# A two-layer decoder trunk on eight cores: load order at the start, separate zero fills, and two buffers for the merge phase's normalized input

## The edit

At the start one tile of x is loaded instead of four; the other three are requested after the first rotary table. The weight loads of a mixer's first phase go in another order. The zero fills cover only the columns that no load writes, and have buffer records of their own; the sign changes of the rotated weights move to where they are first used. In the merge phase XNT has two buffers, and the normalization of tile t+1 is emitted before gate block 4 of tile t. The convolution phase's end offset is raised to 32768 bytes to make room.

```diff
-        for t in range(NT):
-            sch.dma("sp", XRES[:, :, tsl(t)], xT_v[:, :, tsl(t)], writes=[bX[c][t] for c in range(KC)],
-                    reads=([bX[0][t - 1]] if t > 0 else []))
+        x_loaded = [False]
+        def load_x_tiles(t0, t1):
+            for t in range(t0, t1):
+                sch.dma("sp", XRES[:, :, tsl(t)], xT_v[:, :, tsl(t)], writes=[bX[c][t] for c in range(KC)],
+                        reads=([bX[0][t - 1]] if t > 0 else []))
+        load_x_tiles(0, 1)
...
# w1_load(l): called at the first mixer's start, and for layer 1 at the start of the first feed-forward
+            bWKZ = Buf()
-            wload(WINB, win_v[:, :, 1536:2208], bWINB)
-            memset("dve", WKR, 0.0, [bWKR])
-            memset("dve", WKRROT, 0.0, [bWKRROT])
+            memset("dve", WKR[:, :, 0:64], 0.0, [bWKZ])
+            memset("dve", WKRROT[:, :, 0:64], 0.0, [bWKZ])
             wload(WKR[:, :, 64:96], kview(wkr[l]), bWKR)
             wload(WKRROT[:, :, 64:96], kview(wkr_rot[l]), bWKRROT)
+            wload(WINB, win_v[:, :, 1536:2208], bWINB)
...
-            ts("dve", WKRROT[:, :, 64:80], WKRROT[:, :, 64:80], -1.0, ALU.mult, reads=[], writes=[bWKRROT])
...
# mixer(l), first phase
-            memset("dve", WQROT, 0.0, [bWQROT])
+            bWQZ = Buf()
+            memset("dve", WQROT[:, :, :, 0:64], 0.0, [bWQZ])
             wload(WQ, kview(w_uq[l]), bWQ)
             for c in range(3):
                 wload(WQROT[:, c, :, 64:96], ..., bWQROT)
-            ts("dve", WQROT[:, :, :, 64:80], WQROT[:, :, :, 64:80], -1.0, ALU.mult, reads=[], writes=[bWQROT])
...
             rope_pass(0)
+            if not x_loaded[0]:
+                load_x_tiles(1, NT)
+                x_loaded[0] = True
             emit_xn(0, l * 8, XNTS[0], bXNTS[0], SQ2, bSQ2, RS2, bRS2, 7)
             for t in range(NT):
...
+                if t == 0:
+                    ts("dve", WKRROT[:, :, 64:80], WKRROT[:, :, 64:80], -1.0, ALU.mult, reads=[], writes=[bWKRROT])
...
+            ts("dve", WQROT[:, :, :, 64:80], WQROT[:, :, :, 64:80], -1.0, ALU.mult, reads=[], writes=[bWQROT])
             sch.barrier()
...
# convolution phase
-            p3_end = al.off
+            p3_end = max(al.off, 32768)
...
# merge phase
-            XNT = al.get([KC, TT], BF16)
+            XNTS = [al.get([KC, TT], BF16) for _ in range(2)]
...
+            emit_xn(0, l * 8, XNTS[0], bXNTS[0], SQ, bSQ, RS, bRS, 7)
             for t in range(NT):
-                emit_xn(t, l * 8, XNT, bXNT, SQ, bSQ, RS, bRS, 7)
+                XNT, bXNT = XNTS[t % 2], bXNTS[t % 2]
                 for j in range(KC):
+                    if j == 4 and t + 1 < NT:
+                        emit_xn(t + 1, l * 8, XNTS[(t + 1) % 2], bXNTS[(t + 1) % 2], SQ, bSQ, RS, bRS, 7)
```

More of the change, by code:

```diff
@@ L364, in w1_load @@
                 wload(WKVV[:, c, :].rearrange("p (h e) -> p h e", e=64), ukv[:, c, :, 64:128], bWKVV)
-            ts("dve", WKRROT[:, :, 64:80], WKRROT[:, :, 64:80], -1.0, ALU.mult, reads=[], writes=[bWKRROT])
-            w1state[l] = (WINB, WKR, WKRROT, WKVK, WKVV, bWINB, bWKR, bWKRROT, bWKVK, bWKVV)
+            w1state[l] = (WINB, WKR, WKRROT, WKVK, WKVV, bWINB, bWKR, bWKRROT, bWKVK, bWKVV, bWKZ)
         def mixer(l):
@@ L371, in mixer @@
                 w1_load(l)
-            (WINB, WKR, WKRROT, WKVK, WKVV, bWINB, bWKR, bWKRROT, bWKVK, bWKVV) = w1state[l]
+            (WINB, WKR, WKRROT, WKVK, WKVV, bWINB, bWKR, bWKRROT, bWKVK, bWKVV, bWKZ) = w1state[l]
             al = Alloc()
@@ L448, in mixer @@
                     cp("dve", CF32[:, oc, :], PS[bk][:], reads=[bPS[bk]], writes=[bCF32[oc]])
+                if t == 0:
+                    ts("dve", WKRROT[:, :, 64:80], WKRROT[:, :, 64:80], -1.0, ALU.mult, reads=[], writes=[bWKRROT])
                 for k in range(KC):
                     mm(PS[4][0:96, :], WKR[:, k, :], XNT[:, k, :], k == 0, k == KC - 1,
-                       reads=[bWKR, bXNT[k]], writes=[bPS[4]])
+                       reads=[bWKR, bWKZ, bXNT[k]], writes=[bPS[4]])
                 for k in range(KC):
                     mm(PS[5][0:96, :], WKRROT[:, k, :], XNT[:, k, :], k == 0, k == KC - 1,
-                       reads=[bWKRROT, bXNT[k]], writes=[bPS[5]])
+                       reads=[bWKRROT, bWKZ, bXNT[k]], writes=[bPS[5]])
                 if t + 1 < NT:
@@ L521, in qproj @@
                     mm(PS[br][0:96, :], WQROT[:, k, h, :], CQN[:, k, tsl(qt)], k == 0, k == 2,
-                       reads=[bWQROT, bCQN[k][qt]], writes=[bPS[br]])
+                       reads=[bWQROT, bWQZ, bCQN[k][qt]], writes=[bPS[br]])
                 cp("act", Q[0:64, h, :], PS[bq][0:64, :], reads=[bPS[bq]], writes=[bQ[h]])
@@ L661, in mixer @@
             assert al.off <= p3_end, al.off
-            bXNT = [Buf() for _ in range(KC)]
+            bXNTS = [[Buf() for _ in range(KC)] for _ in range(2)]
             bMERGED = [Buf() for _ in range(KC)]
@@ L841, in ffn @@
                     c0 += G
+        if not do_mixer:
+            load_x_tiles(1, NT)
+            x_loaded[0] = True
         for l in layers:
```

## What the kernel has to compute

```python
# D_MODEL=1024, SEQ=2048, BATCH=8, DEPTH=2, N_HEADS=8, QK_NOPE=64, QK_ROPE=32, Q_LORA=384, KV_LORA=256
def token_mixer(xn, cos, sin, ...):
    b_g, c_g, u, c_q, c_kv, k_r, g_conv, g_mla = jnp.split(xn @ w_in, offsets, axis=-1)
    y_conv = (b_g * causal_short_conv(c_g * u, conv_w)) @ w_conv_out
    q = (rmsnorm(c_q, q_norm) @ w_uq).reshape(b, s, N_HEADS, QK_NOPE + QK_ROPE)   # rope on the last 32
    kv = (rmsnorm(c_kv, kv_norm) @ w_ukv).reshape(b, s, N_HEADS, QK_NOPE + V_HEAD)
    k_pe = apply_rope(k_r, cos, sin)                                              # shared by the heads
    y_mla = causal_block_attention(q_full, k_full, v).reshape(b, s, -1) @ w_mla_out
    merged = jax.nn.sigmoid(g_conv) * y_conv + jax.nn.sigmoid(g_mla) * y_mla
    return merged @ w_o

def reference(x, ...):
    for l in range(DEPTH):
        x = x + token_mixer(rmsnorm(x, attn_norm[l]), ...)
        hn = rmsnorm(x, ffn_norm[l])
        x = x + (swiglu(hn, ...) if l % 2 == 0 else moe_swiglu(hn, ...))          # 8 experts, top 2
    return rmsnorm(x, final_norm)
```

## The kernel as it stood

| | before |
|---|---|
| median of 2 runs | 4688.72 us (4623.82 to 4753.62) |
| profiled execution, its own time | 4529.79 us |
| its span, slowest core | 4528.2 us (all cores 4515.5 to 4528.2) |
| granted TensorE clock, mean of a core | 0.900 to 0.905 |
| PE / DVE / ACT / POOL busy | 86% / 42% / 27% / 6% |
| chain that ended last | PE 80%, ACT 8%, DVE 5%, issue 4%, DMA 3% |
| one square of a 128x512 tile of XRES on ACT (x288) | 621 ns |
| one scaling of XRES to XNT on DVE (x288) | 745 ns |

### Profiler output for the unedited kernel

One profiled execution on the slowest core, in us unless ns is written; L12 is line 12 of the kernel. 1 busy time (PEld: TensorE's weight loads), 2 busy tenths in 40 slices (PEclk: granted clock), 3 DMA queues, 4 the chain that ended last, 5 costly groups with the idle time before them and its releaser, 6 DMA issues.

```text
span 4528.2 us, 50592 instructions; the slowest of 8 cores (4515.5 to 4528.2 us)
## 1 busy us (share of the span) xinstructions
PE 3905.9 (86%) x16648; PEld 1672.4 (37%) x16648; DVE 1880.0 (42%) x2833; ACT 1220.7 (27%) x2181; POOL 284.0 (6%) x369
## 2 busy tenths in 40 slices
PE   1667778888999566778898799999999999999997
PEld 0223323333444223322344544444444444444442
DVE  1554244333333455315443244444434344444445
ACT  0556732222111255772222211111111111111112
POOL 0000000001110000000000011111111111111110
PEclk9688878998999778877898599999999999999998
DMA  5000131006331000023101033333333333323332
GB/s 106 2 1 1 29 56 19 1 11 66 36 40 22 9 2 1 1 36 48 19 1 22 3 40 36 40 38 40 38 40 38 35 36 35 38 34 38 35 36 79
DMA packets 287547, 136.50 MB, mean 30 GB/s; under 512 B 251456, under 2 KB 254400, under 8 KB 287296
## 3 DMA queue, kind: packets, MB, share of 16 engines
q0 software_dynamic: 276816, 115.30, 21.8%
q1 hardware_dynamic: 10480, 17.97, 1.3%
HBM read 240.13 MB, written 8.39 MB: 55 GB/s over the span
## 4 chain that ended last, share of the span: by engine, by line
PE 80%; ACT 8%; DVE 5%; issue 4%; DMA 3%; ACTq 0%; DVEq 0%; POOL 0%; SPq 0%; POOLq 0%
PE PS L265 80%; ACT ARENA L270 5%; DVE ARENA L274 2%; ACT ARENA L293 2%; DVE ARENA L278 2%; DMA XRES<-xT 1%; DMA ARENA<-w_in 1%; ACT L270 1%; DMA ARENA<-wq_rot 0%; DMA ARENA<-wkr_rot 0%; DMA ARENA<-w_ukv 0%; DVE XRES L274 0%; ACTq L182 0%; DVE ARENA L284 0%; DVEq L182 0%
## 5 line engine op out<-in xcount | busy, mean ns | idle before, releaser
L265 PE MATMUL PS<-ARENA 128*128 128x512 bf16 (+4 forms) x15616 | 3610.5, 390 | 241.5 <-ACT ARENA L270 91.7
L265 PEld LDWEIGHTS PS<-ARENA 128*128 128x128 bf16 (+3 forms) x15616 | 1529.4, 102 | 2263.7 <-issue 715.9
L270 ACT ACTIVATE ARENA<-PS 128x512 f32<-128x512 f32 (+5 forms) x1324 | 717.0, 565 | 2133.8 <-PE PS L265 2095.2
L274 DVE TENSOR_TENSOR ARENA<-ARENA,PS 128x512 f32<-128x512 f32 (+2 forms) x696 | 477.8, 687 | 1454.9 <-PE PS L265 1448.8
L274 DVE TENSOR_TENSOR XRES<-XRES,PS 128x512 f32<-128x512 f32 x704 | 483.5, 687 | 378.5 <-PE PS L265 378.3
L265 PE MATMUL PS<-ARENA,ONESB 128*128 128x512 bf16 (+1 forms) x392 | 187.0, 498 | 325.6 <-ACT ARENA L270 252.3
L274 DVE TENSOR_TENSOR ARENA<-ARENA 128x512 bf16<-128x512 f32 (+4 forms) x576 | 385.0, 668 | 157.5 <-ACT ARENA L293 89.0
L278 DVE SCALAR_TENSOR_TENSOR ARENA<-XRES,VECS,ARENA 128x512 bf16<-128x512 f32 (+1 forms) x288 | 194.0, 745 | 254.0 <-ACT ARENA L270 251.8
L270 ACT ACTIVATE ARENA<-XRES 128x512 bf16<-128x512 f32 x288 | 165.7, 621 | 242.8 <-PE PS L265 162.0
L265 PEld LDWEIGHTS PS<-ARENA,ONESB 128*128 128x128 bf16 (+1 forms) x392 | 40.3, 103 | 473.3 <-issue 470.2
L138 POOL DMA_DIRECT2D ARENA<-w_gate_e x88 | 77.8, 885 | 1395.9 <-PE PS L265 1116.6
(11 more groups left out here) (39 smaller groups left out, 502.0 us busy)
## 6 DMA issues: line engine op xcount, KB each, us to landing
ARENA<-w_gate_e POOLq DMA_DIRECT2D x88, 256.0 KB, 4.3
ARENA<-w_up_e POOLq DMA_DIRECT2D x88, 256.0 KB, 4.7
ARENA<-w_down_e POOLq DMA_DIRECT2D x88, 256.0 KB, 5.0
XRES<-xT SPq DMA_DIRECT2D x4, 2048.0 KB, 9.6
ARENA<-w_in POOLq DMA_DIRECT2D x4, 2048.0 KB, 18.2
outT<-ARENA SPq DMA_DIRECT2D x32, 256.0 KB, 3.7
ARENA<-w_in POOLq DMA_DIRECT2D x2, 3072.0 KB, 24.1
ARENA<-w_gate POOLq DMA_DIRECT2D x22, 256.0 KB, 4.3
```

The lines of the kernel that those rows point to most:

```text
L265: sch.op("pe", lambda h: h.matmul(out, lhsT=lhsT, rhs=rhs, start=start, stop=stop, skip_group_check=True), reads=reads, writes=writes)
L270: sch.op("act", lambda h: h.activation(out=out, in_=in_, func=func, bias=bias, scale=scale), reads=reads, writes=writes)
L274: sch.op(eng, lambda h: h.tensor_tensor(out=out, in0=in0, in1=in1, op=op), reads=reads, writes=writes)
```

## On the chip

New time over old: 0.9761, so faster.

| | before | after |
|---|---|---|
| median | 4537.24 us (10 runs) | 4427.11 us (12 runs) |
| profiled execution, span of the slowest core | 4528.2 us | 4424.2 us |
| PE busy | 3905.9 us | 3891.5 us |
| mean granted TensorE clock of a core | 0.900 to 0.905 | 0.902 to 0.907 |

The ratio is 0.9761, 95% interval 0.9749 to 0.9773: 2.4% faster, 110 us between the medians. That leaves six runs of before, 4527.7 to 4537.9 us with a median of 4533.9, and seven after, 4421.8 to 4427.4 us with a median of 4424.9: 109 us.

What follows compares the result with a forecast made beforehand. TensorE was taken to set the pace, with its idle gaps as what can be won; 50 + 12 + 36 + 5 = 103 us off 4688.7 gave 4586 us, 2.2% less. The range reached down because of the 4529.8 us profiled execution; its bounds are not given.

Steps and rivals of the forecast that it cites:

- The start: Before the first projection matmul: earlier weight requests and no VectorE wait put normalized data near 40 us, weights near 48; gain about 50 us.
- the merge term: Between output projection and next gates: 10.6 us lost per tile, 6 us saved by the new place, six times: 36 us.
- Layer 1: Layer 1's start: only its wait for the query weights, 61.10 to 75.5 us in layer 0, goes; 12 us.
- The first feed-forward: First feed-forward: the 13.36 us wait for rotated key weights goes, but weights and normalization bind soon after; 5 us.
- The other way: Gate-block waits eat the merge gain, x loads starve first weights until 75 us; 25 + 12 remain, 4650 us; within 2%: 0.40.

## Afterwards

### Why the prediction was right in its sum and wrong in its range

**The main cause.** The kernel is 110 us faster because two places where TensorE had nothing to do were cut. The first projection matmul starts at 48.2 us instead of 96.9, and each merge phase takes 22 us less (280.2 to 258.2 and 280.1 to 258.5). Projections and attention of layer 1 gain 10.3 us and the first feed-forward 5.6. The merge gains because the normalization of the next tile stands where TensorE has other matmuls to do: put back at the head of its tile, alone, the kernel took 4468.6 to 4471.0 us against 4421.8 to 4427.4. The start gains because VectorE no longer waits for the rotated query weights and the weights no longer wait for three more tiles of x: with the sign change of the query weights put back alone the kernel took 4483 us, with all of x requested up front again alone 4442.6 and 4448.8 us. What the zero fills and the new order of the weight loads bring by themselves was not measured.

**The size of the gain was right, the time and its range were not.** The sum was 50 + 12 + 36 + 5 = 103 us, against 110 us between the medians and 104 between the profiled executions. The step that failed is the anchor, the time from which the sum was taken: the 103 us were subtracted from 4688.7 us, the median of two runs, although the profiled execution beside them had taken 4529.8. The ten runs later had their median at 4537.2, so the forecast of 4586 us lies 159 us over the measured 4427, which is below the whole range. Worked from the profiled execution, the same sum gives 4427 us. A prediction whose terms come from one trace has to be anchored on that trace's own time.

That the sum comes so near the 104 us is in part luck: the merge term was 7.6 us too small, start and layer 1 together 3.0 us too large, and three stages of layer 0 that the forecast put at nothing became 4.5 us longer (1.9, 2.2 and 0.4), which no run here explains.

**The start: 50 us said, 48.7 measured.** The forecast had the weights landing near 48 us because they would share the DMA engines with x, and they did: 29.5 us from issue to landing. With the later x tiles held back until the weights had landed, the same load took 16.8 us and the projections began at 41.4 us. The Trainium skill ("DMA: Bandwidth & Descriptors", section "Issuing engines are not separate DMA queues") says that loads issued by different engines run on the same 16 DMA engines and interleave; the trace agrees, with 29.5 us against 16.8 for one load.

**What the forecast did not say: the two waits of the start are worth more together than apart.** With all of x up front and the sign change moved, the projections began at 71.2 us; with x deferred and the sign change at its old place, at 89.9 us; with both, at 48.2; before, at 96.9. Apart they save 25.7 and 7.0 us, together 48.7. Deferred x loads alone let the weights start 28 us sooner but share the DMA engines with them, and VectorE stood behind the last of the query weights, at 68.5 us. Only once it waits for none of them does the early x tile turn into early work.

**Layer 1: 12 said, 10.3 measured (13.4 by the medians over the eight cores).** The forecast took it from the wait of 61.10 to 75.5 us in layer 0, which is 14.4 us and not 12. It is mostly the same sign change; put back alone, it made that stage 8.5 us longer (11.2 by the medians). The rest fits the zero fills: before, the load of the rotated query weights waited 3.0 us for one in layer 1, and now it does not. No run took them back alone.

**The merge: 36 said, 43.6 measured.** The mechanism held: TensorE waits for the squares, 2.9 us per tile as forecast (though the forecast's own figures, eight times 0.62 - 0.22, give 3.2), and Ln, Exp and the scalings run beneath the gate matmuls. Two sizes were off. The loss per tile before was put at 10.6 us and is 11.8. The gap itself, with the eight sums counted as work, loses 9.7 us; the forecast had left the sums in it. What it left out is what follows: the matmuls behind the gap ran at half clock at first, 1.9 us, and the output projection waits 0.2 us for the last block's product. And 1.7 us was charged for blocks that hold the attention product's one bank (a bank is a part of PSUM, the memory that matmuls write to): the trace shows no such wait. The eight scalings took 5.4 us together where 6.0 had been counted, and the half clock after the sums had pushed block 5's use of that bank back: by the pace of its matmuls it comes near 797.5 us, an estimate, and the product that frees it was done at 796.3. A slow stretch of the same length, 1.7 us, stood in the term's place. So 11.8 - 4.8 = 7.0 us are saved per tile where 6 were forecast, 42 us in six tiles.

**The second buffer is not what pays.** Two buffers with the normalization at its old place gave nothing (4468.6 to 4471.0 us). One buffer, with the normalization ahead of the output projection, took 4461 us as long as that projection went round two banks, since TensorE waited 5.75 us for a residual add behind the scalings; going round six banks it took 4426.8 to 4429.2 us, 2 to 4 us more than the changed kernel.

**The first feed-forward: 5 said, 5.6 measured (3.5 by the medians over the cores).** The wait for the rotated key weights, 13.4 us in the chain before, is gone. From the first load issue to the first gate matmul it was 35.7 us and is 30.2: the sums of the last tile's normalization end at 971.9 us and the first up weights come at 972.1, so the two bind together, as the forecast had it.

**The other way was not near.** It had the gate blocks eat the whole merge gain, and the x loads starve the first weights until 75 us. They came at 48, and 4.8 us of 11.8 are still lost per merge tile.

### What to carry to other kernels

An engine that works through its instructions in order waits at the first one whose data is late, so a small touch-up of late data (here a sign change of 0.26 us) belongs where the data is first used, not behind its load. Put a chain that TensorE must feed but not wait for (sums, Ln, Exp, scalings) ahead of matmuls that need nothing of the engines in that chain until it is through: count the banks; a second input buffer may not be needed. And where two waits stand one behind the other, take away both: here they were worth 25.7 and 7.0 us apart and 48.7 together. Take the time that a sum is subtracted from out of the same execution as its terms.

### What the runs showed of the hardware

**A gap costs more than itself.** Stretches of one merge tile before: length, busy time of each engine with its number of instructions, granted TensorE clock, DMA share, GB/s.

```profile
801.49:805.00 3.51, 1.88 (x5) 0.47 (x5) 0.34 (x1) 3.31 (x6) 0.00 (x0) 1.00 0.00 0
805.00:809.00 4.00, 0.38 (x1) 0.10 (x1) 0.69 (x2) 2.51 (x3) 0.00 (x0) 0.76 0.00 0
809.00:813.85 4.85, 4.10 (x8) 0.77 (x9) 4.70 (x8) 0.00 (x0) 0.00 (x0) 0.50 0.00 0
813.85:817.00 3.15, 3.15 (x8) 1.13 (x9) 0.00 (x0) 1.88 (x2) 0.00 (x0) 0.50 0.02 5
817.00:820.00 3.00, 3.00 (x14) 1.31 (x13) 1.22 (x2) 0.60 (x1) 0.00 (x0) 0.95 0.00 0
```

and of the changed kernel, ahead of its shorter gap and behind it:

```profile
749.03:782.05 33.02, 33.02 (x153) 15.02 (x154) 12.29 (x18) 5.64 (x10) 0.00 (x0) 1.00 0.00 0
...
786.70:788.00 1.30, 1.30 (x5) 0.47 (x4) 0.00 (x0) 1.01 (x1) 0.00 (x0) 0.50 0.00 0
788.00:790.00 2.00, 2.00 (x7) 0.78 (x6) 0.30 (x1) 1.50 (x3) 0.00 (x0) 0.56 0.00 0
790.00:792.00 2.00, 2.00 (x11) 0.92 (x10) 2.00 (x4) 1.75 (x2) 0.00 (x0) 1.00 0.00 0
```

Before, TensorE did one matmul in 4 us; the granted clock fell to 0.50, the level of 1.2 GHz, and stayed there until 817 us, 3 us into dense matmuls. Now it falls even after 4.65 us in which TensorE did the eight sums at the pace of the squares: seven matmuls stand 0.43 us apart instead of 0.2158, and with the one ahead of them that is 1.7 us. The Trainium skill ("TensorE: Matmul & The Clock Gate", section "Wait — 56ns, not 53.3ns?") gives 426.7 and 215.7 ns from start to start for 512 columns at the two levels; these traces agree, with 0.43 and 0.2158 us.

**The full clock held under eight busy cores.** In the profiled execution of the changed kernel, from 749.03 to 782.05 us the granted clock was 1.00 on seven of the eight cores and 0.97 on the other, all in the merge phase. From 2600 to 4300 us, in the experts, TensorE was 98 to 99% busy on every core and the granted clock 0.98.
